# Row sums and small gates in 32-column groups, and another step order ahead of the triangular solve

## The diff under test

The start is rewritten, the order of the steps changes, and four raw slots serve the own features.

- **Row sums in column groups.** `add_sums` no longer makes 128 equal rows of 1024 columns. The 1024 tokens are cut into four quarters of 256, and the sums of quarter q go to PSUM partitions 32q to 32q+31 (four matmuls with a 32-column stationary operand). No sums are added ahead on DVE; each slice is summed on PE inside the k loop, one slice late. DVE squares three slices instead of two.
- **Gates in column groups.** `gates(k)` multiplies the raw x in float32 with `wg` (32 columns, 8 of them used, `g_mix` folded in) in the same four quarters, inside the k loop. The 48 matmuls behind the loop are gone.
- **rstd.** ACT takes logarithm and exponent on 128 x 256 (`rs`); PE widens it to 128 equal rows with four matmuls (`widen`, between the second and third piece of step 0), and ACT copies those out. `cols` uses 128-partition operands.
- **Seven matmuls ahead of the loop** on constant data, while x is still loading.
- **x first.** The second weight block is loaded after x slice 5 instead of before slice 1.
- **Steps.** The small decay stages move up by one to three steps; the taps of the first feature follow the decay; `kk` and `prep` of a head share one step and come later than `tok`; the exponent of the decay (`dec`) comes a step before. `inv` moves from step 18 to 15 and the solve is spread over 12 steps instead of 9. `LEVELS0` stays 29.
- **DVE in a step.** `ahead.to` (lo parts) now comes before `empty`; the `rstd` factor and taps of `conv_q` and `query` move to the next step (`finish_query`).
- **conv_q and query on PE.** Two matmuls per slice on hi and lo of h together, where one of the two used hi only.
- **Raw slots.** Blocks of own features use four raw slots.

```diff
+FIRST_OWN_BLOCK = JOBS[FIRST_OWN].pieces[0][0]
+OWN_RAW = (FIRST_OWN_BLOCK % EARLY_RAW, EARLY_RAW + WIDE_RAW, 1 - FIRST_OWN_BLOCK % EARLY_RAW, EARLY_RAW + WIDE_RAW + 1)
...
-SOLVES = 9
-SOLVE_STEPS = [range(1 + 30 * n // SOLVES, 1 + 30 * (n + 1) // SOLVES) for n in range(SOLVES)]
+SOLVES = 12
+SOLVED_BY = (0, 3, 5, 7, 8, 8, 9, 11, 14, 17, 21, 26, 30)
+SOLVE_STEPS = [range(1 + a, 1 + b) for a, b in zip(SOLVED_BY, SOLVED_BY[1:])]
...
+KK_STEPS = (10, 11, 12, 14)
+INVERSE0 = 15
...
-        put(step + 1, "kk", h)
-        put(step + 2, "prep", h)
-        put(step + 3, "diag", h)
+    for h, step in enumerate(KK_STEPS):
+        put(step - 1, "dec", h)
+        put(step, "kk", h)
+        put(step, "prep", h)
+        put(step, "diag", h)
...
-        SQUARES_BY_DVE = (3, 5)
-        SQUARE_SUMS = {3: (0, 1, 2), 4: (2, 3, 3), 5: (0, 2, 3), 6: (4, 5, 4)}
+        SQUARES_BY_DVE = (1, 3, 5)
+        QUARTER = S // 4
...
-                if k < EARLY_RAW:
-                    sp.dma_start(raw[k][:, :], blocks[k]).then_inc(raw_loaded[k], 16)
+                if k in (0, KT - 2):
+                    n = 0 if k == 0 else 1
+                    sp.dma_start(raw[n][:, :], blocks[n]).then_inc(raw_loaded[n], 16)
...
+            g.memset(spread_row[:, :, :], 0.0)
+            pool.drain()
+            for q in range(4):
+                last = g.memset(spread_row[SUB * q:SUB * q + 1, q, :], 1.0)
+            last.then_inc(row_made, 1)
...
             act.wait_ge(sum_ready, 1)
+            A(rs[:, :], pair_b[:, 0:QUARTER], ACT.Ln, bias=eps_col, scale=1.0 / D)
+            act.drain()
+            A(rs[:, :], rs[:, :], ACT.Exp, scale=-0.5).then_inc(rs_made, 1)
             for c in range(2):
-                A(rstd[:, half_of(c)], pair_b[:, half_of(c)], ACT.Ln, bias=eps_col, scale=1.0 / D)
-                act.drain()
-                A(rstd[:, half_of(c)], rstd[:, half_of(c)], ACT.Exp, scale=-0.5).then_inc(rstd_made, 1)
+                act.wait_ge(wide_ready, c + 1)
+                A(rstd[:, half_of(c)], pair_b[:, half_of(c)], ACT.Copy).then_inc(rstd_made, 1)
...
-                if k in SQUARE_SUMS:
-                    a, b, by_act = SQUARE_SUMS[k]
-                    dve.drain()
-                    dve.wait_ge(sq_act, by_act)
-                    TTs(sq[a][:, :], sq[a][:, :], sq[b][:, :], ALU.add).then_inc(sq_added, 1)
...
+                ahead.to(weights_by(step - 1))
+                for j in ENDED[step - 1] if step else ():
+                    if JOBS[j].kind in ("conv_q", "query"):
+                        finish_query(j)
                 for j in ENDED[step]:
                     if not EMPTIED_BY_ACT[j]:
                         empty(j)
-                ahead.to(weights_by(step - 1))
...
-            def gates(k, a):
-
-                first, end = k + a == 0, k == KT - 1 and a == 1
-                mm(one2[:, 0:OLD], wg[:, k, :], h_old[a][:, k, :], start=first, stop=False)
-                mm(one2[:, OLD:BANK], wg[:, k, :], h_new[:, a, k, 0:BANK - OLD], start=False, stop=end)
-                return mm(one2[:, BANK:S], wg[:, k, :], h_new[:, a, k, BANK - OLD:], start=first, stop=end)
+            def gates(k):
+
+                for q in range(4):
+                    last = mm(one[0][quarter(q), 0:QUARTER], wg[:, k, :], x_sb[:, k, q * QUARTER:(q + 1) * QUARTER],
+                              start=(k == 0), stop=(k == KT - 1))
+                return last
...
+                for q in range(4):
+                    last = mm(pair_b[quarter(q), 0:QUARTER], first_ones[:, :], sq[k][:, q * QUARTER:(q + 1) * QUARTER],
+                              start=(k == 0), stop=(k == KT - 1))
...
+            def widen():
+
+                pe.wait_ge(rs_made, 1)
+                for q in range(4):
+                    last = mm(pair_b[:, q * QUARTER:(q + 1) * QUARTER], spread_row[:, q, :], rs[:, :], start=True, stop=True)
+                    if q % 2:
+                        last.then_inc(wide_ready, 1)
+
+            pe.wait_ge(ones_made, 1)
+            pe.wait_ge(row_made, 1)
+            for n in range(7):
+                mm(banks[3][0:SUB, 0:QUARTER], first_ones[:, :], spread_row[:, 0:2, :], start=True, stop=True)
...
-                if k == 5:
-                    add_sums(0, 3, 0)
-                if k == 6:
-                    add_sums(4, 4, 0)
-            add_sums(6, 4, 5)
-            add_sums(7, 4, 6)
-            pe.wait_ge(wg_made, 1)
-            for k in range(KT):
-                for a in range(2):
-                    last = gates(k, a)
+                if k == 0:
+                    pe.wait_ge(wg_made, 1)
+                last = gates(k)
+                if k:
+                    add_sums(k - 1)
+            add_sums(KT - 1)
             last.then_inc(g8_ready, 1)
```

More of the change, by code:

```diff
@@ L283, in put @@
         at.setdefault(step, []).append((name, n))
-    put(0, "rows")
     put(1, "cols")
-    put(2, "decay")
-    put(3, "rates")
-    put(4, "cum")
-    put(5, "ends")
-    put(5, "gc")
-    for n, step in enumerate((6, 6, 11, 11, 17, 17, 19, 22)):
+    put(1, "decay")
+    put(1, "rates")
+    put(2, "cum")
+    put(2, "ends")
+    put(3, "gc")
+    for n, step in enumerate(SILU_STEPS):
         put(step, "silu", n)
@@ L1575, in _ @@
                 for j, i in PIECES[step]:
+                    if step == 0 and i == 2:
+                        widen()
                     piece(j, i)
```

144 lines of the change are left out of this document (83 added, 61 removed).

## What the kernel has to compute

```
h     = rmsnorm(x, g_mix)            # x * rsqrt(mean(x*x) + eps) * g_mix
proj  = h @ w_in                     # q|k|v of mixer A, q|k|v of mixer B (before the convolution),
                                     # z, beta (4), decay (4), branch gates
y_a   = chunked_band_attention(q_a, k_a, v_a, rel_bias)
c     = silu(causal_depthwise_conv(conv_in, conv_w))       # 4 taps, q_b|k_b|v_b
beta  = sigmoid(beta_raw)
g     = -exp(a_log) * softplus(decay_raw + dt_bias)
gc    = cumsum(g)                                          # inside a chunk
a_mat = tril_strict(beta * (k @ k.T) * exp(gc_i - gc_j))
T     = inverse(I + a_mat)                                 # triangular solve
for each chunk:  w = T @ (beta*v - ... state);  o = ... q @ state ... ;  state = exp(g_last)*state + w.T @ kdec
merged = sigmoid(gate_a) * (y_a @ w_branch_a) + sigmoid(gate_b) * (rmsnorm(o) * silu(z) @ w_branch_b)
x = x + merged @ w_out
x = x + (silu(gate) * up) @ w_down                         # feed-forward, width 2816
x = x + sigmoid(rmsnorm(x) @ w_ple_gate) * (p @ w_ple_proj)
out = rmsnorm(x)
```

## The kernel as it stood

| | before |
|---|---|
| median of 3 runs | 498.21 us |
| the profiled execution | 498.63 us |
| its span on the slowest core (core 0) | 496.5 us |
| spans of the 8 cores | 487.8 to 496.5 us |
| PE busy | 442.2 us (89%) |
| DVE busy | 344.1 us (69%) |
| ACT busy | 261.5 us (53%) |
| from HBM | 84.88 MB, 172 GB/s over the span |

### One profiled run, no edit

The page is one execution under the profiler, slowest core; times in us unless marked ns, Lnnn a source line. Parts: engine busy times, 40 slices in busy tenths (PEclk is TensorE's granted clock), DMA queues, the critical chain, the costliest instruction groups (busy, mean ns, idle before and its releaser), DMA issues.

```text
span 496.5 us, 7409 instructions; the slowest of 8 cores (487.8 to 496.5 us)
## 1 busy us (share of the span) xinstructions
PE 442.2 (89%) x2812; PEld 384.5 (77%) x2812; DVE 344.1 (69%) x529; ACT 261.5 (53%) x457; POOL 21.5 (4%) x47
## 2 busy tenths in 40 slices
PE   3799989999999759999779999998889899999693
PEld 2658989899997549999779878887666688887482
DVE  3865246766788883254655678767789899887873
ACT  4922016576521034542121579766578787777585
POOL 0000001031200005100000000000000000000000
PEclk9989879999999996999898999999999999999977
DMA  8790006521011112223524199957999999999921
GB/s 224 269 242 12 21 23 131 125 65 47 10 52 42 59 69 86 87 87 126 174 93 137 51 315 326 344 174 237 325 282 292 298 342 334 321 336 322 335 103 42
DMA packets 24226, 86.41 MB, mean 174 GB/s; under 512 B 2784, under 2 KB 3072, under 8 KB 23808
## 3 DMA queue, kind: packets, MB, share of 16 engines
q1 hardware_dynamic: 21312, 76.37, 47.4%
q10 hardware_dynamic: 2096, 6.96, 4.8%
q0 software_dynamic: 784, 2.62, 2.7%
HBM read 84.88 MB, written 0.54 MB: 172 GB/s over the span
## 4 chain that ended last, share of the span: by engine, by line
PE 59%; DVE 18%; DMA 9%; ACT 6%; DVEq 4%; issue 3%; ACTq 1%; SPq 0%
PE acc L1378 12%; PE acc L1586 11%; DMA raw<-blocks 7%; PE six L1378 7%; PE six L1424 4%; PE six L1586 4%; DVE w L584 3%; PE acc L1364 3%; DVE kvb L1044 3%; PE acc L1372 2%; DVE Y L1176 2%; DVE solved L1173 2%; DMA x_sb<-x_t 2%; PE six L1394 2%; PE six L1626 2%
## 5 line engine op out<-in xcount | busy, mean ns | idle before, releaser
L580 ACT ACTIVATE w<-raw 128x1024 fp32r<-128x1024 f32 x66 | 67.9, 1055 | 49.3 <-DMA raw<-blocks 42.9
L584 DVE TENSOR_TENSOR w<-raw,w 128x1024 fp32r<-128x1024 f32 x66 | 78.9, 1218 | 11.1 <-ACT w L580 8.0
L1378 PE MATMUL acc<-h_new,w 128*128 128x320 f32 x376 | 67.9, 334 | 6.3 <-DVE w L584 6.3
L584 DVE TENSOR_TENSOR wl<-raw,wl 128x1024 fp32r<-128x1024 f32 x54 | 64.0, 1221 | 5.3 <-ACT wl L580 5.1
L1378 PEld LDWEIGHTS acc<-h_new,w 128*128 128x128 f32 x376 | 61.7, 206 | 6.8 <-DVE w L584 6.7
L580 ACT ACTIVATE wl<-raw 128x1024 fp32r<-128x1024 f32 x54 | 54.4, 1056 | 7.1 <-DMA raw<-blocks 6.7
L1586 PE MATMUL acc<-wl,hT 128*128 128x512 f32 x204 | 50.4, 398 | 0.4 <-DVE wl L584 0.3
L1586 PEld LDWEIGHTS acc<-wl,hT 128*128 128x128 f32 x204 | 38.5, 191 | 9.7 <-issue 0.7
L1378 PE MATMUL six<-h_new,w 128*128 128x320 f32 x184 | 32.8, 332 | 0.0
L1044 DVE SCALAR_TENSOR_TENSOR kvb<-convin,params,kvb 128x1024 f32<-128x1024 f32 x24 | 30.8, 1284 | 1.8
L1378 PEld LDWEIGHTS six<-h_new,w 128*128 128x128 f32 x184 | 30.8, 208 | 0.0
(11 more groups left out here) (253 smaller groups left out, 806.9 us busy)
## 6 DMA issues: line engine op xcount, KB each, us to landing
raw<-blocks SPq DMA_DIRECT2D x136, 512.0 KB, 8.9
x_sb<-x_t SPq DMA_DIRECT2D x8, 512.0 KB, 12.0
bias<-bias ACTq DMA_DIRECT2D x4, 640.0 KB, 8.0
aT_all<-masks ACTq DMA_DIRECT2D x1, 2048.0 KB, 11.1
aT_all<-gc_rows POOLq DMA_DIRECT2D x1, 2048.0 KB, 15.5
gains<-gains ACTq DMA_DIRECT2D x1, 1536.0 KB, 13.4
Lc<-aT_all POOLq DMA_DIRECT2D x16, 32.0 KB, 2.1
x_res<-x_own ACTq DMA_DIRECT2D x1, 512.0 KB, 6.6
```

What stands on the lines that cost most here:

```text
L580: nc.scalar.activation(w_part(n, 0), raw_block(n), ACT.Copy).then_inc(hi_made, 1)
L584: nc.vector.tensor_tensor(w_part(n, 1), raw_block(n), w_part(n, 0).bitcast(f32), ALU.subtract).then_inc(lo_made, 1)
L1378: last = mm(bank_of(j)[:, :job.width], w_part(n, a)[:, part * P:(part + 1) * P], h, start=(first and a + b == 0), stop=(end and a == 1))
```

## Expected

It took gates in the start, PE's waits for DVE in the middle and weight loading last as bounds. 496.5 - 18.2 - 3.7 - 5.1 - 7 = 462.5 us of span, forecast 464 us, range 455 to 482.

## Measured

Faster: a run takes 6.6% less time than it did.

The changed kernel takes 464.96 us (median of four executions, 464.78 to 466.96), the kernel before beside it 498.12 us. The ratio is 0.9343, with a 95% interval from 0.9302 to 0.9384: 33 us less. The forecast was 464.0 us. (Executions in which one die ran slower than the other are left out of all ratios, and where too few of a kernel are left, the table of experiments gives no ratio.)

What follows compares the result with a forecast made beforehand.

Steps and rivals of the forecast that it cites:

- What bounds the kernel: Four stretches, cut at 46.7, 184.9 and 281.5 us: in the second and third PE waits for DVE.
- The start: Up to step 0: sums and gates in overlapping column groups let step 0 begin at 28.5 instead of 46.66 us, -18.2.
- PE ends the last slice at 24.8 + 2.2: End of the slice loop: PE finishes at 27.0 us, 2.2 us after DVE's last lo part at 24.8.
- the seven early matmuls run while PE has nothing to do: Before the first slice: the early matmuls use idle PE time; no time was added for them.
- Steps 0 to 14: Step 0 to the taps of step 14: waits and slow clock go, 77.5 us becomes 73.8, -3.7.
- the solve: Taps of step 14 to the inverse: DVE's 60.7 us becomes 55.6 as `kdec`, `prep` and a wait move earlier, -5.1.
- The recurrence: From `n32` on: two lo-part waits, up to 6.3 us, and about 1.5 us slow clock behind each go; -7 taken.
- The last stretch: Attention, merge and feed-forward: moves as a whole with what comes before, still 215 us long.
- rival 4: The last stretch gives a third of the gain back because its weights cannot come sooner: 475 us, chance 0.04.
- Rivals 1 and 3: Column groups run one after another: at full clock 482 us, chance 0.1; at PE's lower clock 521 us, 0.03.
- Rival 2: Reordering only moves waits: DVE gains nothing at the solve, the recurrence finds a new wait; 476 us, chance 0.12.

Runs made afterwards that it cites:

- taps_first: The changed kernel with the first feature's taps back in their old place, ahead of the decay and `rates`; ratio to the kernel before 0.9399.
- dve_order_back: The changed kernel with DVE's old order at the end of a step (results and query taps before lo parts), four raw slots kept; ratio to before 0.9473.
- levels30: The changed kernel with everything from `n32` on one step later, the inverse made where it was; ratio to the kernel before 0.9451.

## Review

### Why the prediction was right, and where it was not

**What bounds the kernel**: right for the second and third stretch. PE waited there where the rows said; taps_first and dve_order_back bring their waits back.

**The start: wrong.** The forecast was 28.5 us for step 0, -18.2; it came at 33.98 on the profiled core, at 30.6 to 34.0 over the cores, and T0 moved by 13.6. The step that failed is "PE ends the last slice at 24.8 + 2.2": it lets DVE's last lo part release the last slice. DVE's end held (24.54 for 24.8; it began its first lo part of h at 9.76 instead of 8.3 and was quicker with them all), and so did the overlap (0.054 us an instruction, the 0.86 us a slice that were taken). But the text had just put a slice at 2.3 us of PE against 2.1 us of DVE, which makes PE the bound: its slices add up from the first on, and DVE's last one releases nothing. By itself that would have cost nothing, as 8.4 + 8 x 2.3 = 26.8 is about the 27.0 of the text. But what the text left to DVE's cover, or at nothing, then went straight into the end:

- two changes of form a slice, 0.3 us: 2.4 us in all at 2.60 for 2.3, which the forecast named and left to DVE (its 0.2 us a change had no row behind it; the runs give 0.17);
- the lower clock in slices 0 and 1: 2.2 us on core 1, priced at nothing since "the seven early matmuls run while PE has nothing to do";
- slice 0's wait for its own operands: 1.2 us;
- the first slice at 9.83 instead of 8.4 us: 1.4 us. The 8.4 was core 0's; the other cores of the kernel before began at 8.5 to 10.2, so this is scatter from core to core.

That is 7.2 us on 26.8, of which 28.5 held 1.7. The slow clock could be read in the kernel before: the first matmul of slice 0 and that of slice 3, core 0, the same instruction:

```profile
8.43 0.66 PE L1405 MATMUL acc<-h_old,w 128*128 128x384 f32 x1 [8.43 <-ACT h_old L744]
...
17.65 0.34 PE L1405 MATMUL acc<-h_old,w 128*128 128x384 f32 x1
```

**Steps 0 to 14 and the solve**: forecast -3.7 and -5.1, together -8.8 us; measured -8.7 by the median of the cores. Term by term it was less close. The taps of step 14 begin 71.6 us after step 0 where the forecast had 73.8. It started from core 0's 77.5, which was 3 us more than the 74.5 of the other seven; against those the stretch is 2.9 us shorter, and the taps behind `rates` alone are worth 3.9 (75.5 in taps_first). From there to the last transpose DVE takes 54.8 us where the forecast had 55.6 instead of 60.7, so the size was right. Its reason was half of it: with `kdec`, `prep` and the exponent moved but the inverse late, DVE takes 58.4, 2.3 us less than before and not 5.1. The early inverse is the other 3.6, and it had no term in the sum, since the text read the 60.7 us as "work with hardly a gap"; DVE was busy 51.6 of them. PE's wait at `n32` came as forecast, 5.6 us. Why PE ends its work 1.1 us behind the same lo part in nearly all kernels stays open.

**The recurrence**: right in its mechanism, too small in size. 10.2 us for 7, above the 9.3 that were called the most. The two waits are 6.4 us as read; what was mis-sized is the rest, 3.8 us and not 3, twice 1.5, at most. That this rest is all slow clock behind the waits was not taken apart; PE's busy time in the stretch fell by 4.3 us (90.19 to 85.93). The wider query matmuls cost nothing that shows, as argued.

**The last stretch**: 215.5 us for 215.3, so rival 4 is out. Rivals 1 and 3 fall by the overlap. Rival 2 said that DVE gains nothing and a new wait comes in the recurrence: none did there, but it is what levels30 showed for the next step in that direction.

So that 464 met 465 is luck. On the two profiled cores, against the forecast's terms, the start came out 5.5 us too long (-12.7 for -18.2), the second stretch 3.0 us shorter (-11.8 for -8.8, the 3 us of core 0), the recurrence 3.1 us shorter (-10.1 for -7) and the last stretch 1.2 us longer: +0.6 us in all.

### What to carry to other kernels

Where two engines feed each other in a loop, compare their cost per turn first: the slower one's turns add up, and the other one's last turn is no release, even at 2.3 against 2.1 us. Then every term of the slower one counts, its clock in the first turns too. Put what an engine needs soonest ahead of long work in its queue: lo parts ahead of taps on DVE gave 10 us with no operation less, the decay ahead of taps another 4. And compare landmarks on all cores, not one core or the total: behind the start they held to under 1 us where the time scattered by several, and the slowest core had a start and a clock that the others did not have.

### What was not expected of the hardware

- Four column groups of the array work at the same time on fp32 matmuls of 128 rows by 32 columns: 0.054 us an instruction of 256 columns, four at the price of one (0.22 us), against 0.171 in one group after another, 3.2 times, and some overlap is left in the latter.
- A change between the 128 x 128 and the 128 x 32 form costs 0.17 us.
- Early matmuls with a gap behind them did not hold the clock dependably: slice 0 was granted 0.50 of full speed, the lower of its two levels, 1.2 GHz, behind 2.3 us of idle on one core, 0.62 to 0.78 behind 1.0 to 1.6 us on five, and 1.00 behind 2.4 us on another. The Trainium skill's page "TensorE: Matmul & The Clock Gate", section "What you observe", shows back-to-back matmuls that begin slow and then run almost twice as fast; the trace agrees: two matmuls of 384 columns took 1.01 us in slice 0 of core 1 and 0.51 in slice 2.
- One wait costs more than its length: 16 query matmuls took 3.89 us behind the wait at `n32`, at a granted clock of 0.50, and 2.11 us ahead of it, at 1.00.
